# Scaling and summing the output gate's eight weight tiles on GpSimd instead of VectorE

**Trace summary.** The page is one execution under the profiler, slowest core; times in us unless marked ns, Lnnn a source line. Parts: engine busy times, 40 slices in busy tenths (PEclk is TensorE's granted clock), DMA queues, the critical chain, the costliest instruction groups (busy, mean ns, idle before and its releaser), DMA issues.

```text
span 540.2 us, 10049 instructions; the slowest of 8 cores (537.4 to 540.2 us)
## 1 busy us (share of the span) xinstructions
PE 480.6 (89%) x3418; PEld 441.6 (82%) x3418; DVE 339.0 (63%) x517; ACT 285.8 (53%) x543; POOL 36.3 (7%) x28
## 2 busy tenths in 40 slices
PE   0279998999999999997599989979999999989996
PEld 0268977899999999985499989869899887989996
DVE  3477686556545344345566685677757867878782
ACT  1192334564646355555567674746767454784330
POOL 0000000000000000031001611011120000000000
PEclk9999999999999999999589998989999889999999
DMA  8999421226242222112347531320179654442701
GB/s 221 323 325 325 153 78 40 79 79 195 79 157 80 77 79 79 41 34 89 72 92 142 121 69 67 104 56 20 61 235 278 214 194 130 149 153 79 272 21 59
DMA packets 24893, 69.17 MB, mean 128 GB/s; under 512 B 2090, under 2 KB 12778, under 8 KB 21626
## 3 DMA queue, kind: packets, MB, share of 16 engines
q1 hardware_dynamic: 24844, 68.53, 41.5%
HBM read 63.17 MB, written 1.18 MB: 119 GB/s over the span
## 4 chain that ended last, share of the span: by engine, by line
PE 63%; DVE 14%; ACT 9%; issue 8%; DMA 3%; SPq 1%; DVEq 1%; ACTq 0%
PE bank L319 13%; PE bank L310 4%; PE bank L311 3%; PE bank L312 3%; PE bank L955 3%; PE bank L973 3%; DMA w_ada<-in_w_ada 3%; PE bank L359 2%; PE bank L939 2%; PE bank L961 2%; PE bank L1442 2%; PE bank L940 2%; PE bank L1443 2%; PE bank L1444 2%; DVE w_sum L637 2%
## 5 line engine op out<-in xcount | busy, mean ns | idle before, releaser
L310 PE MATMUL bank<-WK_hi,x_hi 128*128 128x512 f32 x128 | 52.8, 413 | 5.9 <-DVE WV_lo L629 5.9
L319 PEld LDWEIGHTS bank<-WV_hi,x_hi 128*128 128x128 f32 x256 | 47.2, 189 | 10.2
L319 PE MATMUL bank<-WV_hi,x_hi 128*128 128x264 f32 (+1 forms) x256 | 51.8, 284 | 0.0
L319 PE MATMUL bank<-WV_lo,x_hi 128*128 128x264 f32 (+1 forms) x256 | 51.7, 283 | 0.0
L319 PE MATMUL bank<-WV_hi,x_lo 128*128 128x264 f32 (+1 forms) x256 | 51.7, 283 | 0.0
L312 PE MATMUL bank<-WK_hi,x_lo 128*128 128x512 f32 x128 | 50.7, 396 | 0.0
L311 PE MATMUL bank<-WK_lo,x_hi 128*128 128x512 f32 x128 | 50.7, 396 | 0.0
L1190 DVE TENSOR_TENSOR Plo<-bank,Phi 128x512 fp32r<-128x512 f32 x48 | 31.8, 686 | 14.3 <-ACT Phi L1073 13.0
L1073 ACT ACTIVATE Phi<-bank 128x512 fp32r<-128x512 f32 x48 | 27.3, 598 | 24.6 <-PE bank L973 24.6
L955 PE MATMUL bank<-Phi,Vs 128*128 128x128 f32 x192 | 36.5, 280 | 3.7 <-DVE Y L1195 3.7
L319 PEld LDWEIGHTS bank<-WV_hi,x_lo 128*128 128x128 f32 x256 | 39.5, 189 | 0.0
(11 more groups left out here) (299 smaller groups left out, 1333.4 us busy)
## 6 DMA issues: line engine op xcount, KB each, us to landing
raw<-in_w_units SPq DMA_DIRECT2D x16, 1024.0 KB, 7.2
w_ada<-in_w_ada SPq DMA_DIRECT2D x16, 512.0 KB, 12.0
x_row<-in_x_rows SPq DMA_DIRECT2D x16, 512.0 KB, 3.4
x_raw<-in_x_blocks SPq DMA_DIRECT2D x14, 512.0 KB, 4.3
unit_raw<-in_w_units SPq DMA_DIRECT2D x7, 1024.0 KB, 8.5
w_raw<-in_w_in SPq DMA_DIRECT2D x8, 512.0 KB, 19.6
w_gate<-in_w_ada SPq DMA_DIRECT2D x8, 512.0 KB, 4.3
Ka<-K SPq DMA_DIRECT2D x7, 512.0 KB
```

Of the source, the lines that this page charges most:

```text
L310: nc.tensor.matmul(out, hi, WKh[:, k, :], start=k == 0, stop=False)
L319: mm = nc.tensor.matmul(out, x, w[:, k, cols], start=first and k == 0, stop=last and k == KT - 1)
```

**Old kernel.**

| what | value |
|---|---|
| measured, median of 3 | 541.47 us |
| the profiled execution | 541.8 us, of which the slowest core's span is 540.2 us |
| spans of the eight cores | 537.4 to 540.2 us |
| TensorE busy, whole span | 480.6 us (89%) |
| VectorE, ScalarE, GpSimd busy, whole span | 339.0, 285.8, 36.3 us |
| TensorE busy, 418 to 498 us | 75.29 of 80 us |
| VectorE busy, 418 to 498 us | 62.34 of 80 us |
| GpSimd busy, 418 to 498 us | 0 |
| granted TensorE clock, 424 to 428, 428 to 430, 430 to 432, 432 to 434 us | 1.00, 0.62, 0.52, 1.00 |
| g_sum operations on VectorE | 0.76 us once, 1.28 us seven times; the last starts at 484.8 us |
| TensorE's use of g_sum (L1608) | starts at 516.5 us |

**Reference program.**

```python
ada = silu(c) @ w_ada + b_ada                      # c: 1 x 1024, w_ada: 1024 x 3072
shift, scale, gate = split(ada, 3)
h = rms_norm(x, norm_g) * (1 + scale) + shift      # x: 2048 x 1024, float32
qa, ka, va, fa, za, qb, kb, vb, zb, ga, gb = split(h @ w_in)
ya = (fox_attention(qa, ka, va, fa) * silu(za)) @ w_o_fox
yb = (swa_attention(qb, kb, vb, sinks) * silu(zb)) @ w_o_swa
merged = sigmoid(ga) * ya + sigmoid(gb) * yb
out = x + gate * (merged @ w_out)
```

**Patch.** GpSimd, which in the last stage only fills the matrix of ones, takes over the eight tiles. It scales a tile in place and then adds it to the sum (the first tile: one operation that writes the sum), as soon as the tile is there. The same buffers, loads and semaphores are used.

```diff
     def gpsimd(pool):
         pool.wait_ge(attended, 1)
         pool.memset(ones[:], 1.0).then_inc(made, 1)
+        steps = keep["pool_steps"].of(pool)
+        for k in range(KT):
+            pool.wait_ge(g_in[k % NWG], 16 * (k // NWG + 1))
+            w = w_gate[k % NWG][:]
+            if k == 0:
+                pool.tensor_scalar(g_sum[:], w, siluc[:, 0:1], None, ALU.mult).then_inc(g_added, 1)
+            else:
+                steps.settle(pool.tensor_scalar(w, w, siluc[:, k:k + 1], None, ALU.mult))
+                pool.wait_ge(g_added, k)
+                pool.tensor_tensor(g_sum[:], g_sum[:], w, ALU.add).then_inc(g_added, 1)
...
     def vector(dve):
...
-            if u < KT:
-
-                dve.wait_ge(g_in[u % NWG], 16 * (u // NWG + 1))
-                if u == 0:
-                    nc.vector.tensor_scalar(g_sum[:], w_gate[0][:], siluc[:, 0:1], None, ALU.mult).then_inc(g_added, 1)
-                else:
-                    dve.wait_ge(g_added, u)
-                    nc.vector.scalar_tensor_tensor(g_sum[:], w_gate[u % NWG][:], siluc[:, u:u + 1], g_sum[:], ALU.mult, ALU.add
-                                                   ).then_inc(g_added, 1)
```

**Predicted.** TensorE was taken to set the pace (busy 75.3 of 80 us from 418 to 498 us), so only its waits could be regained: 1.6 - 0.3 = 1.3 us gained, giving 540.2 us, range 538.0 to 542.3 us.

**After the run.** The kernel now needs 0.9% more time.

The changed kernel takes 546.42 us (median of 4 runs, 544.33 to 547.28), the kernel before 541.12 us (median of 4): a ratio of 1.009, 95% interval 1.0067 to 1.0113, so about 5 us slower. Executions in which one die ran at a lower clock than the other throughout are left out of every comparison here.

The account below looks back on a forecast made before the run.

Parts of the forecast that it names:

- 0.3 us on the path, the rest absorbed: Tiles on GpSimd landing beside `U_lo` and `Z`: 0.3 us lost, mostly near 420 us, the rest absorbed in VectorE's idle time.
- The gain of 0.9 us ahead of QSa: Before QSa, where TensorE waits 1.3 us: without the first tile VectorE's next `U_lo` starts about 0.9 us sooner.
- The gain of 0.7 us at `m_a`: Chain through the second branch to `m_a`: without the last tile's 1.28 us ahead of it, TensorE's 0.7 us wait goes.
- the removal, hoped to bring 1.6 us: VectorE freed of the eight tiles, 9.7 us of work: up to 1.6 us gained at QSa and `m_a` together.
- GpSimd's own time: Eight tiles on GpSimd: two operations of about 1.9 us each, some 28 us, finished well before `g_sum`'s use at 516.5 us.
- The counter-case of the forecast: GpSimd's first operations hold up `U_lo` and `Z`: QSa wait 3.3 us, clock low longer, 543.5 us; chance of slower 0.23.

**Why the prediction was wrong.**

The forecast was a gain of 1.3 us, 540.2 us with a range to 542.3; measured were 546.42 us against 541.12 us.

**Main cause.** When the second tile is there, GpSimd's addition, which reads two tiles from SBUF (the core's on-chip memory), meets VectorE's `Z` (a gate's input times its sigmoid), which has two inputs in SBUF as well. `Z` waits until the addition is over: 2.88 to 2.89 us instead of 0.69 on five of eight cores. `Z` stands ahead of the copy of the queries to `QSa`, for which TensorE waits, and that wait goes from 0.4 us (1.3 on one core) to 2.8 to 3.4 us. This wait, with a lower clock behind it, makes the kernel about 5 us slower. Shown by four changes: with GpSimd's first tile held until QSa was copied the kernel took 541.57 us against 541.58 us before; with each addition replaced by a second scaling of the tile it took 540.97 us; with the sum left out on both engines 538.88 and 541.42 us in two runs; and the kernel before with GpSimd operations of the same sizes put beside it took 545.15 and 545.66 us.

**The step that failed: "0.3 us on the path, the rest absorbed".** The forecast saw that the two engines get in each other's way (a VectorE operation of 0.17 us took 1.54 us, to the end of GpSimd's operation), but took 0.3 us for it and expected VectorE's idle time to absorb the rest. On core 5 it cost 3.0 us of wait at QSa (3.4 less 0.4). Behind that wait TensorE's clock stood at 0.50, the 1.2 GHz level, for longer: the granted clock in stretches of 2 us (0.99, 0.50, 0.50, 0.50, 0.81 from 426 us, against 0.67, 0.50, 0.98 from 428 us before) adds up to 3.4 us of full-speed time lost against 1.7. Together 4.7 us, of which the core's last stage shows 4.0 (134.8 against 130.8); where the rest comes back was not traced. The median core lost 4.1 us (135.0 against 130.9). Over the whole last stage, counted in the same way, the five cores with the long wait lost 5.1 to 8.6 us to the low clock; before, four of them lost 3.8 to 3.9 us and one nothing. On four of the five the low clock so took more than the wait grew by (1.8 to 3.0 us); how much of it the wait alone brings was not separated. Where `Z` escaped (three cores), the addition held a `khl`, the low part of the keys, for 2.6 us instead, and TensorE waited 0.8 to 2.3 us for `Y`, the forgetting attention's output.

**What collides with what.** Beside GpSimd's addition the two-input `Z` took 2.88 us instead of 0.69. The Trainium skill, page "SBUF — State Buffer", section "Who interferes with whom", states that a VectorE instruction with two SBUF inputs contends with a GpSimd instruction that reads SBUF. The trace agrees with that for the addition. The QSa copy, which reads PSUM (the matmul banks), kept its 1.27 us for two beside GpSimd's scaling. The same page of the Trainium skill, section "SBUF: two separate sides", lets whichever of two such instructions starts first keep the shared pair of SBUF ports for the whole instruction. For GpSimd's scaling the trace differs, since a `VS` (the low part of the values) held by one ended 1.4 us before it did, and there the measurement decides.

**The gain of 0.9 us ahead of QSa: not there.** The forecast counted on VectorE's next `U_lo` starting sooner without the first tile's operation ahead of it. This was read from core 1, the only core with a wait of 1.3 us. There `U_lo` did start 0.8 us sooner in the last stage (10.82 us into it instead of 11.66), and the collision took more than that back. The other seven cores waited 0.4 us, and on six of these, core 5 among them, `U_lo` waited 0.45 us for ScalarE even with the tile's operation ahead of it (0.42 us on the seventh). With the sum left out on both engines the wait was still 0.3 to 0.5 us.

**The gain of 0.7 us at `m_a`: not there.** The forecast let this wait go, because the last tile's 1.28 us stood ahead of the chain to `m_a`, the first branch's projection times its gate. The wait is 0.6 us after and 0.6 us with the sum left out altogether. In both, `U_lo` behind the place of the last tile waits 0.89 us (core 5) for ScalarE's `U_hi`: that had come in time when the 1.28 us stood ahead of it, and is the next limit once they are gone. So the removal, hoped to bring 1.6 us, shows 0.5 us at most (a median last stage of 130.4 against 130.9 us). Even this comes with three cores whose clock did not fall (128.3 us; one such core before, 128.8), and one trace does not show that the removal spared the fall.

**GpSimd's own time: mis-sized, without harm to the deadline.** Estimated at 28 us for the eight tiles, it was 45.2 us on core 5 (25.3 + 17.1 + 2.8): a scaling takes at least 2.84 us, not 1.9, and up to 5.13 us when it waits for VectorE. That the sum would be ready in time was right: it was at 479.6 us, and TensorE's use of it came at 519.4 us.

**Right, but priced too low.** The counter-case of the forecast named this very mechanism, a wait of 3.3 us at QSa and a clock low for longer, at 543.5 us, and the chance of slower was put at 0.23; the wait came at 2.8 to 3.4 us on five cores, the time at 546.42 us.

**What stays open.** The traced run took 544.33 us, the least of the four; the others took 546.03 to 547.28 us, and no trace tells what they lost beyond the traced one. In the traced run the core with the longest last stage (138.9 us) had begun it first, at 402.1 us. An estimate from these rows: begun at the median of 406.1 us, it would have ended at 545.0 us instead of 541.0, 2.2 us behind the slowest core of that run.

**What to carry to other kernels.**

Before moving work to GpSimd, list the VectorE operations that run while it works and that it can hold (here those with two SBUF inputs, and a `TENSOR_SCALAR` in SBUF), and price each that stands ahead of TensorE at the full length of the two-input GpSimd operation it may meet, not at an average share. Read the expected gain from all cores, not from the slowest alone, and ask which engine's result comes next once the removed work is gone. If the work has to be on GpSimd, the moment at which it starts can decide: the same operations, begun 17.0 instead of 7.1 to 10.0 us into the last stage, cost nothing in the time here.

**What the runs showed of the hardware that was not expected.**

- GpSimd's scaling of a 128x1024 float32 tile by a column, one tile input, takes 2.85 us; its addition of two such tiles takes 2.4 us.
- The addition keeps VectorE's two-input operations out to its end (2.2 us of delay to `Z`). It also keeps out a `TENSOR_SCALAR` with one tile input: one of 128x8, 0.17 us alone, took 2.27 us in the changed kernel (core 2) and ended 0.04 us after the addition. Not delayed beside it were a reduction of one SBUF tile (`top<-sc`, 2.29 us) and operations with one of their two inputs in PSUM (`Y<-Y,bank`, 1.27 us for two; both on core 0).
- A scaling lets two-input operations go before its end. Those that one held ended as if they had started 1.9 us before its end, whatever their length: a `khl` of 0.29 us alone ended 1.59 us before it, a `Z` of 0.69 us 1.20 us before it, a `U_lo` of 2.29 us 0.41 us after it. The delays to `Z`, `VS` and `khl` were 0.9 us at most.
- VectorE keeps GpSimd out as well: 5.13 us for a scaling beside a `U_lo` of 2.28 us is its own 2.85 us and the whole of `U_lo`.
